# Six of eight attention heads scored in two passes, with high keys copied beside the forget sums

## What was changed

Heads 2 to 7 get a second key tile of 1024 columns each: one half of its partitions is a copy of the high keys of the head, the other half a copy of the 64 partitions of `neg_ct` that hold the forget sums. The half of `qp_lo` that was zero now holds the selection of these sums, so that one pass over the new tile does what the second and third pass did. The copies are made by transfers from on-chip memory to on-chip memory: four of 256 KB for a pair of heads. Those of heads 2 to 5 go over the cached keys and those of heads 6 and 7 over the cached values, once these are used. Heads 0 and 1 keep three passes.

The two history columns of the sample piece move to the end of the own columns, so that blocks other than C and h, and the output projections, are 138 columns wide. VectorE puts the columns back in order when it makes `u_sb`.

```diff
-OC = HALO + P + HALO + QS
-YC = OC - HALO
-S0 = P + HALO
+YC = P + QS
+UC = P + HALO + QS
+OC = HALO + UC
+S0 = P
...
+        kd_a = region(ckt_at, spot[0])[0]("kd_a", [P, 4, SEQ], F32R)
+        kd_b = region(first, first + PB * AD * 4)[0]("kd_b", [P, 2, SEQ], F32R)
...
+            def load_kd(p):
+
+                for odd, (r, other) in enumerate(HALVES):
+                    i = 2 * p + odd
+                    sp.dma_start(kd(i)[r, :].bitcast(F32), kt[r, i, :].bitcast(F32)).then_inc(kd_loaded[p - 1], 16)
+                    sp.dma_start(kd(i)[other, :].bitcast(F32), neg_ct[0:HD, 0:SEQ].bitcast(F32)).then_inc(kd_loaded[p - 1], 16)
...
             sp.dma_start(cv[:, :, :], cached_v).then_inc(cache_v_loaded, 16)
             load_block(NOWN + 2)
+            sp.wait_ge(cache_scored, 2)
+            sp.wait_ge(kt_low_made, PB)
+            sp.wait_ge(*c_taken(3))
+            sp.wait_ge(*c_taken(4))
+            sp.wait_ge(c_cleared, 1)
+            load_kd(1)
+            load_kd(2)
 
             sp.wait_ge(k_gained, 2)
             sp.dma_start(k_own, k_out[:, :]).then_inc(k_stored, 16)
...
+            sp.wait_ge(cache_weighed, 2)
+            load_kd(3)
             for b in range(NOWN + 4, NOWN + NOUT):
                 load_block(b)
...
                 if kind == "h":
-                    dve.tensor_tensor(u_sb[:, :], got, c_sb[:, :], ALU.mult).then_inc(block_taken, 1)
+                    for to, c0, n in ((0, 0, HALO + P), (HALO + P, HALO + YC, HALO), (UC - QS + HALO, HALO + P, QS)):
+                        ins = dve.tensor_tensor(u_sb[:, to:to + n], got[:, c0:c0 + n], c_sb[:, c0:c0 + n], ALU.mult)
+                    ins.then_inc(block_taken, 1)
...
+                        for odd, (_, other) in enumerate(HALVES):
+                            first_of = sel_s[0:HD, QUAD + odd * QS:P:QUAD].bitcast(F32)
+                            ins = dve.tensor_copy(qp_lo[other, 2 + odd:NH:2, :], first_of.unsqueeze(2).to_broadcast([HD, CJ - 1, P]))
...
+                    pe.wait_ge(kd_loaded[i // 2 - 1], 64)
...
                     pe.matmul(out, qp_hi[:, i, :], kt[:, i, cols], start=True, stop=False)
-                    pe.matmul(out, qp_lo[:, i, :], kt[:, i, cols], start=False, stop=False)
-                    m = pe.matmul(out, sel[:, i, :], neg_ct[:, cols], start=False, stop=half == 0)
+                    if i < 2:
+                        pe.matmul(out, qp_lo[:, i, :], kt[:, i, cols], start=False, stop=False)
+                        pe.matmul(out, sel[:, i, :], neg_ct[:, cols], start=False, stop=half == 0)
+                    else:
+                        pe.matmul(out, qp_lo[:, i, :], kd(i)[:, cols], start=False, stop=half == 0)
```

More of the change, by code:

```diff
@@ L151, in build @@
         u_sb = conv("u_sb", [P, OC], F32)
-        y_cv = conv("y_cv", [P, YC], F32)
+        y_cv = conv("y_cv", [P, UC], F32)
         a_sq = region(conv_at, spot[0])[0]("a_sq", [P, CJ, YC], F32)
@@ L192, in build @@
         cv = put("cv", [P, PB, AD], F32)
-        sel = put("sel", [P, NH, P], F32R)
+        sel = put("sel", [P, 2, P], F32R)
         neg_ct = put("neg_ct", [P, NB * P], F32R)
@@ L212, in build @@
         put, spot = region(x_at + KD * 2 * P * 4)
+        ckt_at = spot[0]
         ckt = put("ckt", [P, CJ, PAST], F32)
+        kd_a = region(ckt_at, spot[0])[0]("kd_a", [P, 4, SEQ], F32R)
+        kd_b = region(first, first + PB * AD * 4)[0]("kd_b", [P, 2, SEQ], F32R)
         y_out = put("y_out", [P, NOUT, YC], F32)
@@ L234, in build @@
         residual_loaded = sem("residual_loaded")
+        kd_loaded = [sem(f"kd_loaded_{i}") for i in range(1, NH // 2)]
         k_stored = sem("k_stored")
@@ L291, in build @@
         sel_made = sem("sel_made")
+        cache_scored = sem("cache_scored")
+        cache_weighed = sem("cache_weighed")
         c_turned = sem("c_turned")
@@ L362, in own_cols @@
         def own_cols(kind):
-            return slice(0, OC) if kind in "Ch" else slice(HALO, OC)
+            return slice(0, OC) if kind in "Ch" else slice(HALO, HALO + YC)
         def score_bank(i):
@@ L378, in x_raw, with kd @@
             return (xr1 if p == 1 else xr0)[:, :].rearrange("p (k n) -> p k n", n=P)
+        def kd(i):
+            return kd_a[:, i - 2, :] if i < 6 else kd_b[:, i - 6, :]
         C_GROUPS = [(8, 12, 0, False), (12, 16, 1, True), (16, 17, 2, False), (0, 4, 0, True), (4, 8, 1, True)]
@@ L482, in _ @@
             load_block(NOWN + 3)
-            sp.dma_start(y_out[:, :, :], x_own[:, :, HALO:OC]).then_inc(residual_loaded, 16)
+            sp.dma_start(y_out[:, :, :], x_own[:, :, HALO:HALO + YC]).then_inc(residual_loaded, 16)
             sp.wait_ge(u_kept, 2 * CJ)
@@ L854, in take_block @@
                     dve.tensor_copy(u_last[:, j, 2:4], u_sb[:, OC - HALO:OC]).then_inc(u_kept, 1)
-                    link(dve.tensor_scalar(y_cv[:, :], u_sb[:, 0:YC], tap[:, j, 0:1], None, ALU.mult))
+                    link(dve.tensor_scalar(y_cv[:, :], u_sb[:, 0:UC], tap[:, j, 0:1], None, ALU.mult))
                     for n in (1, 2):
-                        link(dve.scalar_tensor_tensor(out=y_cv[:, :], in0=u_sb[:, n:n + YC], scalar=tap[:, j, n:n + 1],
+                        link(dve.scalar_tensor_tensor(out=y_cv[:, :], in0=u_sb[:, n:n + UC], scalar=tap[:, j, n:n + 1],
                                                       in1=y_cv[:, :], op0=ALU.mult, op1=ALU.add))
                 if kind == "B":
-                    dve.tensor_tensor(z[:, j, :], got, y_cv[:, :], ALU.mult).then_inc(block_taken, 1)
+                    dve.tensor_tensor(z[:, j, 0:P], got[:, 0:P], y_cv[:, 0:P], ALU.mult)
+                    dve.tensor_tensor(z[:, j, S0:YC], got[:, S0:YC], y_cv[:, UC - QS:UC], ALU.mult).then_inc(block_taken, 1)
                     dve.wait_ge(block_taken, b + 1)
@@ L937, in _ @@
                         for odd, (r, _) in enumerate(HALVES):
-                            ins = dve.tensor_tensor(qp_lo[r, odd:NH:2, :], q_f[r, :, 0:P], qp_hi[r, odd:NH:2, :].bitcast(F32),
-                                                    ALU.subtract)
+                            dve.tensor_tensor(qp_lo[r, odd:NH:2, :], q_f[r, :, 0:P], qp_hi[r, odd:NH:2, :].bitcast(F32), ALU.subtract)
+                        for odd, (_, other) in enumerate(HALVES):
+                            first_of = sel_s[0:HD, QUAD + odd * QS:P:QUAD].bitcast(F32)
+                            ins = dve.tensor_copy(qp_lo[other, 2 + odd:NH:2, :], first_of.unsqueeze(2).to_broadcast([HD, CJ - 1, P]))
                         ins.then_inc(q_ready, 1)
@@ L996, in _ @@
             for half in range(2):
-                first_of = sel_s[:, half * QS:P:QUAD].bitcast(F32)
-                ins = dve.tensor_copy(sel[:, half:NH:2, :], first_of.unsqueeze(2).to_broadcast([P, CJ, P]))
+                first_of = sel_s[:, half * QS:half * QS + 1].bitcast(F32)
+                ins = dve.tensor_copy(sel[:, half, :], first_of.to_broadcast([P, P]))
             ins.then_inc(sel_made, 1)
@@ L1064, in _ @@
                 top(i)
-                if i == 2:
-                    dve.memset(att_t[:, :, P:S0], 0.0)
                 if i == 3:
@@ L1261, in _ @@
                 for j in range(CJ):
-                    pe.matmul(ps[j * QUAD:(j + 1) * QUAD, S_BANK + half, :], qs[:, j, :], ckt[:, j, half * 512:(half + 1) * 512],
-                              start=True, stop=True)
+                    m = pe.matmul(ps[j * QUAD:(j + 1) * QUAD, S_BANK + half, :], qs[:, j, :], ckt[:, j, half * 512:(half + 1) * 512],
+                                  start=True, stop=True)
+                m.then_inc(cache_scored, 1)
             for g in (3, 4):
@@ L1330, in weigh_sample @@
                         rows_j = slice(j * QUAD, (j + 1) * QUAD)
-                        pe.matmul(ps[rows_j, 2, 0:P], pt_s[:, b, rows_j], cv[:, b, j * P:(j + 1) * P], start=b == 0, stop=False)
+                        m = pe.matmul(ps[rows_j, 2, 0:P], pt_s[:, b, rows_j], cv[:, b, j * P:(j + 1) * P], start=b == 0, stop=False)
+                m.then_inc(cache_weighed, 1)
                 if part:
@@ L1500 @@
         own_x[HALO:HALO + P] = x[c * P:(c + 1) * P]
-        own_x[HALO + S0:] = xs[q0:q0 + QS]
+        own_x[HALO + P:HALO + YC] = xs[q0:q0 + QS]
         state = np.zeros_like(a["state_conv"][0, 0])
@@ L1504 @@
             own_x[0:HALO] = x[c * P - HALO:c * P]
-            own_x[HALO + P:HALO + S0] = xs[q0 - HALO:q0]
+            own_x[HALO + YC:] = xs[q0 - HALO:q0]
         else:
```

## The program it belongs to

```
h = rmsnorm(x, norm_g)
q, k, v, g_a, f_pre, cb, cc, ch, g_c = jnp.split(h @ w_in, SPLIT_POINTS, axis=-1)
q, k = rmsnorm(q, q_g), rmsnorm(k, k_g)                  # per head
c = cumsum(log_sigmoid(f_pre + b_f))
s = q.k * 64**-0.5 + c_q - c_k;  s = where(k_pos <= q_pos, s, -1e30)
att = softmax(s) @ v
u = cc * ch;  z = cb * sum(conv_w[i] * u_pad[:, i:i+n] for i in range(3))
mix = concat([rmsnorm(att, att_g) * silu(g_a), rmsnorm(z, conv_g) * silu(g_c)])
out = x + mix @ w_out
```

## Where the time went without the edit

| what | value |
| --- | --- |
| executions of the kernel before | 214.95, 234.81, 235.06 us (median 234.81) |
| the profiled execution | 215.44 us |
| its span on the slowest core | 213.7 us (eight cores 209.8 to 213.7) |
| TensorE matmul busy | 202.9 us, 95% |
| VectorE / ScalarE / GpSimd busy | 114.1 / 88.7 / 13.7 us |
| chain that ended last | TensorE 81%, transfers 11%, VectorE 3%, ScalarE 2% |
| granted TensorE clock | 0.983 of full speed |

### Its profile

One profiled execution on the slowest core, in us unless ns is written; L12 is line 12 of the kernel. 1 busy time (PEld: TensorE's weight loads), 2 busy tenths in 40 slices (PEclk: granted clock), 3 DMA queues, 4 the chain that ended last, 5 costly groups with the idle time before them and its releaser, 6 DMA issues.

```text
span 213.7 us, 3803 instructions; the slowest of 8 cores (209.8 to 213.7 us)
## 1 busy us (share of the span) xinstructions
PE 202.9 (95%) x1533; PEld 192.2 (90%) x1533; DVE 114.1 (53%) x263; ACT 88.7 (42%) x168; POOL 13.7 (6%) x28
## 2 busy tenths in 40 slices
PE   8199899999999999999999999999999899999994
PEld 8099899999999999999999999999967678889993
DVE  0184482834725323696624630176947789775342
ACT  2374534664623344430436232751257445433410
POOL 3000600000000000000000002003000000001033
PEclk9859999999999999999999999999999999999999
DMA  5979895599997445053452231993999300110003
GB/s 84 275 240 301 276 277 206 173 297 324 282 352 305 142 153 199 0 199 125 169 196 101 98 98 15 250 337 139 298 325 293 135 5 0 55 46 0 3 0 107
DMA packets 12721, 36.76 MB, mean 172 GB/s; under 512 B 1696, under 2 KB 3872, under 8 KB 12576
## 3 DMA queue, kind: packets, MB, share of 16 engines
q1 hardware_dynamic: 12704, 36.52, 52.6%
HBM read 35.14 MB, written 1.37 MB: 171 GB/s over the span
## 4 chain that ended last, share of the span: by engine, by line
PE 81%; DMA 11%; DVE 3%; ACT 2%; SPq 1%; issue 0%; POOLq 0%
PE ps L1159 22%; DMA w_raw<-in_w_kvf 11%; PE ps L1118 11%; PE ps L1119 11%; PE ps L1120 11%; PE ps L1365 7%; PE ps L1350 4%; PE ps L1313 4%; PE ps L1297 2%; DVE w_lo L791 2%; PE ps L1299 2%; PE ps L1298 2%; ACT w_hi L518 2%; PE ps L1149 2%; PE ps L1247 1%; PE ps L1262 1%
## 5 line engine op out<-in xcount | busy, mean ns | idle before, releaser
L1118 PE MATMUL ps<-w_hi,xh 128*128 128x320 f32 (+1 forms) x192 | 64.3, 335 | 5.0 <-DVE xh L786 4.7
L1119 PE MATMUL ps<-w_lo,xh 128*128 128x320 f32 (+1 forms) x192 | 62.2, 324 | 0.0
L1120 PE MATMUL ps<-w_hi,xh 128*128 128x320 f32 (+1 forms) x192 | 62.1, 323 | 0.0
L1118 PEld LDWEIGHTS ps<-w_hi,xh 128*128 128x128 f32 x192 | 36.8, 192 | 5.9 <-issue 4.9
L1120 PEld LDWEIGHTS ps<-w_hi,xh 128*128 128x128 f32 x192 | 36.8, 192 | 0.0
L1119 PEld LDWEIGHTS ps<-w_lo,xh 128*128 128x128 f32 x192 | 36.8, 192 | 0.0
L1159 PE MATMUL ps<-ho,ring 128*128 128x140 f32 (+1 forms) x240 | 30.7, 282 | 0.0
L1159 PEld LDWEIGHTS ps<-ho,ring 128*128 128x128 f32 x240 | 30.0, 189 | 0.0
L791 DVE SCALAR_TENSOR_TENSOR w_lo<-w_raw,small_f,w_hi 128x1032 fp32r<-128x1032 f32 (+2 forms) x9 | 10.6, 1183 | 15.8 <-ACT w_hi L518 15.7
L1159 PE MATMUL ps<-ho,w_raw 128*128 128x140 f32 (+1 forms) x144 | 18.6, 282 | 0.0
L1159 PEld LDWEIGHTS ps<-ho,w_raw 128*128 128x128 f32 x144 | 18.1, 189 | 0.0
(11 more groups left out here) (181 smaller groups left out, 258.2 us busy)
## 6 DMA issues: line engine op xcount, KB each, us to landing
ring<-in_w_blocks SPq DMA_DIRECT2D x20, 512.0 KB, 6.6
w_raw<-in_w_blocks SPq DMA_DIRECT2D x12, 512.0 KB, 6.0
w_raw<-in_w_kvf SPq DMA_DIRECT2D x8, 516.0 KB, 7.7
xt<-in_x_rows SPq DMA_DIRECT2D x8, 512.0 KB, 6.1
xr<-in_x_tiles SPq DMA_DIRECT2D x6, 512.0 KB, 5.8
ckt<-in_cached_kt SPq DMA_DIRECT2D x2, 1024.0 KB, 10.1
cv<-in_cached_v SPq DMA_DIRECT2D x1, 2048.0 KB, 11.9
xr<-in_x_tiles SPq DMA_DIRECT2D x2, 384.0 KB, 9.0
```

The lines of the kernel that those rows point to most:

```text
L1118: pe.matmul(out, a_hi, b_hi_, start=first, stop=False)
L1119: pe.matmul(out, a_hi, b_lo_, start=False, stop=False)
L1120: return pe.matmul(out, a_lo, b_hi_, start=False, stop=last)
```

## A guess before measuring

TensorE was taken to bound the kernel from first score to last output projection. Passes 2.8 us plus columns 0.45 us, in all 3.2, less 0.3 us, took 215.2 us to 212.3 us, range 211.0 to 216.5.

## Measured

New time over old: 1.0076, so slower.

The changed kernel is not faster: against the kernel before the ratio of the times was 1.0076, with an interval of 1.0045 to 1.0107, about 216.8 us from the 215.2 that the prediction starts from, where 212.3 was predicted. The same kernel, unaltered, timed again beside the experiments, gave 1.0009 (0.9976 to 1.0041), 216.05 against 215.69 us. So it lies between no change and one per cent slower; neither comparison has the gain. In some executions of either kernel one die, or both, runs at a much lower clock (232 to 243 us); the ratios leave these out, and also three without that clock, of 216.39 us in the first timing and 218.35 and 219.05 us in the second.

What follows compares the result with a forecast made beforehand.

Steps and rivals of the forecast that it cites:

- what comes is 3 MB of transfers, off TensorE: Cost side of the change: 3 MB of added copy transfers that do not run on TensorE.
- the first megabyte: Copies for the first pair of heads: issued about 161.7 us, landing 166 to 168 us, just before needed at 169.0 us.
- The term of the passes: Heads 2 to 7 on TensorE: twelve 512-column passes removed at 0.23 us each, saving 2.8 us.
- that of the narrower columns: Some 256 TensorE products lose two columns each, about 0.03 us per sixteen products, saving 0.45 us.
- the loop of maximum, exponential and scale: VectorE and ScalarE work at heads 2 and 3, not shortened, becomes about equally late as TensorE; 0.3 us taken off.
- what was taken off for early heads: Deduction of 0.3 us from the gain at heads 2 and 3; later heads were to keep theirs.
- The sentence on the other side: First megabyte lands at 173 us or after, stopping TensorE 4 us or more ahead of head 2; ends about 217 us.

## Review

### Why the prediction was wrong

The prediction was 212.3 us, from 215.2, with a range of 211.0 to 216.5. The kernel came out 0.8% above the kernel before in the first comparison and 0.1% in the second.

The main cause is the copies for heads 6 and 7. They land after TensorE wants them: ahead of head 6 it stood still for up to 2.4 us in the profile of the changed kernel, for about 1 us or more on six of eight cores. With these copies left out and three passes put back for these two heads the kernel took 213.27 us (ratio to the kernel before 0.9911, 0.9878 to 0.9944), although it runs four passes more than the changed kernel. So the narrower columns and heads 2 to 5 bring a gain, and the copies for heads 6 and 7 take it back.

The step that failed: "what comes is 3 MB of transfers, off TensorE", of which only the first megabyte was given a landing time. The last megabyte was not priced at all. On core 3 of the profile eight copies stand ahead of it, then two stores, a weight block and the residual, which the kernel before issued at 150 to 152 us, and three small stores; all of these now go out from 160.6 us on. The transfer engines were 99% to 106% busy by the profile from 165 to 185 us, at 233 to 277 GB/s. The sum that was left out: 2 MB of copies, 1.5 MB of stores, block and residual, and then the last 1 MB of copies are 4.5 MB, and at 0.25 MB per us they take 18 us, to about 179 us at best. Head 6 was due at 183.4 us on this core. That leaves some 4 us for everything else that the engines carry, the weight blocks issued behind the copies among it, and the last copy landed at 184.8 us.

The first megabyte was estimated too early as well, at little cost. Its four issues were put at some 2 us and its landing at 4.3 to 6.3 us behind the first of them (166 to 168 us, from 161.7). The issues took 3.1 to 3.9 us, and on the two cores where head 2 waited for a copy, for 0.2 and 0.4 us, the last one landed 7.7 and 7.8 us behind the first issue. On the other six head 2 did not wait.

That this is a matter of bytes on full engines and less of the order of issue: with the last four copies issued ahead of three small stores the kernel took 215.98 us, no less, and the wait ahead of head 6 was 0.9 us on average over the cores, where the changed kernel had 1.1; on core 3 the copies took 7.8 to 11.0 us to land in place of 4.5 to 8.0. With the copies at half the bytes, as many of them, the wait was gone on every core. The second of these runs issued faster as well, so how much of the delay the slow issues themselves make is not settled.

The removed work was sized nearly right. The term of the passes was 2.8 us and that of the narrower columns 0.45, in all 3.2, less 0.3 for the loop of maximum, exponential and scale. With two passes and no copies, in a kernel that leaves the forget sums of heads 2 to 7 out, the time was 213.13 us, 2.6 us under the kernel before beside it. The columns gave 0.48 us between the first own block and the first score (124.30 to 123.82 us on most cores of the changed kernel). From the first score to the end it took 2.2 us less. Some 0.2 us of that are the output projections, whose 128 products lose two columns too and were not counted (an estimate, by the same 0.03 us for sixteen). So the passes gave about 2 us of 2.8: what was taken off for early heads was too little, about 0.7 us in place of 0.3. It also came from another place than the scaling of head 2's probabilities, which still ended 0.6 us ahead of their transposes (0.8 before): a transpose of the sample's output waited 0.5 us for ScalarE, which makes that output behind the exponential of head 2.

The sentence on the other side named the right kind of event at the wrong place: late copies stopping TensorE ahead of head 2 for 4 us. They stopped it ahead of head 6, for up to 2.4 us, and the time it gave, about 217 us, is near the first comparison by another sum. The range ended at 216.5 us, just short of it. The second comparison, 216.05 us, lies inside the range, but the gain that was forecast is missing there too.

What stays open is the rest of the loss, and with it the difference between the two comparisons. The executions of the changed kernel scatter (214.85 to 219.05 us in the second one) while those without copies for heads 6 and 7 lie within 0.9 us. The clocks on record point at a second cost of the late copies. In nine of the twelve executions behind the two ratios, all five of the first and four of seven of the second, the slowest core had a mean granted clock of 0.968 to 0.976. No core fell below 0.98 in 29 executions of the kernel before, nor in the 17 of the kernels in which head 6 didn't wait for a copy (none made, half the bytes, or heads 2 to 5 alone). A mean of 0.976 in place of 0.984 over 213 us is, by an estimate, 1.7 us of work at full clock. With the last copies put off until the wait was 5.2 to 8.4 us, the granted clock fell to half on all cores for some microseconds, their mean was 0.959 to 0.977, and the time rose to 222.98 us. So in most executions the late copies seem to cost the slowest core a stretch at half clock beside the wait; that it stands behind the wait in the changed kernel is not shown, since the profiled execution of 215.47 us had none there.

### What to carry to other kernels

A copy that takes a pass off the bounding engine has to be priced to the last byte: write down, for each consumer, what stands ahead of its transfer in the queue, at the rate of a full queue, and when the consumer will be due after it has become faster. Moving an issue earlier didn't help here while the transfer engines were full; with half the bytes the wait was gone. The metric takes the slowest core, so look at the wait and the clock of every core in every execution: one profile showed the waits, but not the lower clocks of most executions. When part of a change pays and its last part waits, keep the first: narrower columns and copies for four heads of six gave 0.9%, the same with copies for all six nothing.

### What the runs showed of the hardware

- Copies from on-chip memory to on-chip memory kept the sixteen transfer engines fully busy at 233 GB/s (165 to 170 us, mostly such copies), while loads from HBM reached 397 GB/s at a busy share of 0.98 (150 to 155 us on core 6 of the same execution). The Trainium skill, "DMA: Bandwidth & Descriptors", section "Where 436 GB/s comes from", gives 435 GB/s as what binds between on-chip memories; the trace doesn't reach that with these copies of 64 rows, and here the measurement decides.
- The issue of one 256 KB copy held SyncE's queue for 0.5 to 2.0 us, that of a 2 MB load from HBM for 0.33 us.
- A pass that contracts over 64 of the 128 rows between passes over all of them took 0.43 us, and so did the full pass behind it, against 0.23. The Trainium skill, "TensorEngine Tiling (Array Packing)", section "Key Properties", says that a change of the tiling mode drains TensorE; the trace agrees, with 0.2 us for each change.
- With the last copies put off, TensorE came back after 6.7 us without work (core 3) at half its clock, the lower of its two levels, 1.2 GHz, for 3 us; in the changed kernel it came back after 2.4 us (core 6) at 1.00.
